# Attention's first three blocks of queries two heads at a step, with the mLSTM rows turned back within the first block

**Trace summary.** The page is one execution under the profiler, slowest core; times in us unless marked ns, Lnnn a source line. Parts: engine busy times, 40 slices in busy tenths (PEclk is TensorE's granted clock), DMA queues, the critical chain, the costliest instruction groups (busy, mean ns, idle before and its releaser), DMA issues. The chain is left out here.

```text
span 3691.8 us, 52589 instructions
## 1 busy us (share of the span) xinstructions
PE 3509.1 (95%) x19344; PEld 2986.9 (81%) x19344; DVE 1801.6 (49%) x3430; ACT 1283.3 (35%) x1860; POOL 510.8 (14%) x435
## 2 busy tenths in 40 slices
PE   8999789999999999999999999997999899879997
PEld 8966677888888887888888799997889689658885
DVE  6344499465666224444444543335445356554333
ACT  3244212366666332222222332222223333333232
POOL 0000104433333001111111010010100000111011
PEclk9999899999999999999999999998999989989998
DMA  3200223444455545666656422221222100112231
GB/s 138 75 23 7 74 69 124 144 146 173 173 188 185 191 144 177 190 193 199 191 190 191 131 89 94 86 92 66 97 81 75 52 1 2 40 68 101 88 101 59
DMA packets 115332, 415.97 MB, mean 113 GB/s; under 512 B 14080, under 2 KB 14208, under 8 KB 112896
## 3 DMA queue, kind: packets, MB, share of 16 engines
q1 hardware_dynamic: 75520, 279.90, 22.7%
q0 software_dynamic: 18944, 67.12, 6.2%
q10 hardware_dynamic: 20736, 67.12, 4.8%
HBM read 344.88 MB, written 69.21 MB: 112 GB/s over the span
## 5 line engine op out<-in xcount | busy, mean ns | idle before, releaser
L394 DVE TENSOR_TENSOR w_lo<-ring,w_hi 128x1024 fp32r<-128x1024 f32 x224 | 275.4, 1230 | 698.6 <-ACT w_hi L390 698.6
L182 DVE TENSOR_TENSOR w_lo<-ring,w_hi 128x1024 fp32r<-128x1024 f32 (+2 forms) x173 | 225.2, 1302 | 591.9 <-ACT w_hi L176 591.9
L390 ACT ACTIVATE w_hi<-ring 128x1024 fp32r<-128x1024 f32 x256 | 271.1, 1059 | 515.8 <-PE ps L443 488.7
L413 PE MATMUL ps<-hn_hi,w_hi 128*128 128x512 f32 x1024 | 409.8, 400 | 16.7 <-POOL w_lo L394 15.7
L413 PE MATMUL ps<-hn_lo,w_hi 128*128 128x512 f32 x1024 | 406.2, 397 | 0.0
L413 PE MATMUL ps<-hn_hi,w_lo 128*128 128x512 f32 x1024 | 404.4, 395 | 0.0
L443 PE MATMUL ps<-units_hi,w_hi 128*128 128x512 f32 x1024 | 399.1, 390 | 2.7 <-DVE units_lo L757 2.7
L443 PE MATMUL ps<-units_lo,w_hi 128*128 128x512 f32 x1024 | 399.1, 390 | 0.0
L443 PE MATMUL ps<-units_hi,w_lo 128*128 128x512 f32 x1024 | 398.9, 390 | 0.0
L176 ACT ACTIVATE w_hi<-ring 128x1024 fp32r<-128x1024 f32 (+2 forms) x173 | 193.2, 1117 | 418.6 <-PE ps L240 382.8
L240 PE MATMUL ps<-f_hn_hi,w_hi 128*128 128x264 f32 (+1 forms) x1056 | 283.5, 323 | 26.7 <-DVE f_hn_lo L816 26.3
(11 more groups left out here) (409 smaller groups left out, 6736.0 us busy)
## 6 DMA issues: line engine op xcount, KB each, us to landing
ring<-in_w_uv SPq DMA_DIRECT2D x256, 512.0 KB, 3.3
ring<-in_f_up SPq DMA_DIRECT2D x88, 512.0 KB, 3.2
expert_units<-scratch ACTq DMA_DIRECT2D x128, 256.0 KB, 2.5
gate_table<-peer ACTq DMA_DIRECT2D x16, 2048.0 KB, 7.2
peer<-gate_table POOLq DMA_DIRECT2D x32, 1024.0 KB, 7.8
peer<-expert_units POOLq DMA_DIRECT2D x128, 256.0 KB, 3.7
ring<-in_w_in SPq DMA_DIRECT2D x29, 512.0 KB, 3.2
ring<-in_w_late SPq DMA_DIRECT2D x25, 512.0 KB, 3.2
```

The source lines that it names most:

```text
L182: self.nc.vector.tensor_tensor(self.l[:, self.slot(k), 0:self.cols], e.ring[:, self.ring(k), 0:self.cols], self.h[:, self.slot(k), 0:self. ...
L390: A_(uh[:, slot(n)], e.ring[:, ring(n), 0:D], ACT.Copy).then_inc(e.hi_done, 1)
L394: ops.tensor_tensor(ul[:, slot(n)], e.ring[:, ring(n), 0:D], uh[:, slot(n)].bitcast(F32), ALU.subtract).then_inc(e.lo_done, 1)
L413: mm = M(e.ps[:, n % 2, :], u[:, slot(n), ch * P:(ch + 1) * P], x[part][:, ch, META:L], start=(ch == 0 and j == 0), stop=(ch == DC - 1 and ...
```

**Old kernel.**

| | before |
|---|---|
| time, median of 3 runs | 3691.36 us |
| profiled execution, its time | 3693.52 us |
| its span | 3691.8 us |
| granted TensorE clock, mean of the span | 0.971 |
| TensorE busy | 3509.1 us (95%) |
| VectorE busy | 1801.6 us (49%) |
| ScalarE busy | 1283.3 us (35%) |
| stretch 265 to 326 us (blocks one to three of attention): TensorE busy, clock | 55.61 of 61.00 us, 0.92 |

**Task.**

```python
# mLSTM, after the chunks: h is (B, L, heads, 128)
h = _rmsnorm(h, out_gain.reshape(M_HEADS, M_HEAD_DIM)).reshape(B, L, M_WIDTH)
h = h * jax.nn.sigmoid(o_pre.astype(f32))
...
# forgetting attention
for start in range(0, L, Q_BLOCK):
    end = min(start + Q_BLOCK, L)
    logits = jnp.einsum('bhtd,bhsd->bhts', qh[:, :, start:end], kh[:, :, :end]).astype(jnp.float32) * scale
    logits = logits + c[:, :, start:end, None] - c[:, :, None, :end]
    mask = np.arange(start, end)[:, None] >= np.arange(end)[None, :]
    logits = jnp.where(mask, logits, -jnp.inf)
    p = jax.nn.softmax(logits, axis=-1).astype(vh.dtype)
    outs.append(jnp.einsum('bhts,bhsd->bhtd', p, vh[:, :, :end]))
```

**Patch.** The 24 items of the first three blocks become 12 steps of two heads each; the 8 items of the last block stay single. A step scores both heads in two neighbouring PSUM banks, takes both maxima with one instruction, keeps both exponentials in separate parts of a row buffer (which now lies in the memory of the mLSTM's weights), turns both and evacuates both with one pair of instructions. The turned tiles of a pair of the first block share bank 4; from the second block on each head has a bank, 4 and 5. The mLSTM's back turns and gates, formerly in items 5, 7, 9 and 11, now lie in steps 2, 3 and 4, the norms in steps 1 and 2, the square root in step 0.

```diff
@@ class Heads, __init__ @@
-    BACK = {5: 0, 7: 1, 9: 2, 11: 3}
+    ROW = T - P + META
...
-        self.fp, self.fpT, self.mx = a.take(2, L), a.take(2, len(TB), P), a.take(2, 3)
+        self.fp = self.pt[:, 0, 0:4 * self.ROW].rearrange("p (n c) -> p n c", n=2)
+        self.fpT, self.mx = a.take(2, 2 * T), a.take(2, 3, 2)
         self.guard, self.den, self.ss, self.t, self.rec = (a.take(4, MH) for _ in range(5))
-        self.items = [(h, b) for b in range(4) for h in range(FH)]
+        self.items = [((h, h + 1), b) for b in range(3) for h in range(0, FH, 2)] + [((h,), 3) for h in range(FH)]
...
@@ orders @@
+        first, behind = {3: ("back", 1), 4: ("back", 3)}, {2: ("back", 0), 3: ("back", 2)}
         for n in range(-1, last + 1):
-            pe += [(x, m) for x, m in (("scores", n + 1), ("mix", n - 1), ("turn", n)) if 0 <= m < last]
+            pe += [("scores", n + 1)] * (n + 1 < last) + ([first[n]] if n in first else [])
+            pe += [(x, m) for x, m in (("mix", n - 1), ("turn", n)) if 0 <= m < last] + ([behind[n]] if n in behind else [])
             act += [(x, m) for x, m in (("soft", n + 1), ("evac", n)) if 0 <= m < last]
             dve += [(x, m) for x, m in (("max", n + 1), ("recip", n), ("scale", n)) if 0 <= m < last]
-            if n % 2 == 0 and n:
-                dve += [("out", n - 1)]
+            if n > 0 and self.items[n - 1][0][-1] % 2:
+                dve += [("out", self.pair(n - 1))]
             if n == -1:
                 pe += [("sum", MH - 1, 3)]
                 act += [("rows", MH - 1), ("square", MH - 1)]
                 dve += [("den", MH - 1)]
             if n == 0:
                 dve += [("inverse",), ("mean1",), ("mean2",)]
+                act += [("root",)]
             if n == 1:
-                act += [("root",)]
+                dve += [("unroot",), ("factor",), ("norm", 0), ("norm", 1)]
             if n == 2:
-                dve += [("unroot",), ("factor",)]
-            if 3 <= n < 3 + MH:
-                dve += [("norm", n - 3)]
-            if n in self.BACK:
-                pe += [("back", self.BACK[n])]
-            if n - 1 in self.BACK:
-                dve += [("gate", self.BACK[n - 1])]
+                dve += [("norm", 2), ("norm", 3), ("gate", 0)]
+            if n == 3:
+                dve += [("gate", 1), ("gate", 2)]
+            if n == 4:
+                dve += [("gate", 3)]
...
@@ place, row, turned @@
+    def pair(self, n):
+        return n if n < 12 else 12 + (n - 12) // 2
     def place(self, n):
-        h, b = self.items[n]
-        return h, b, TB[b][0], (n % 2) * 1024
+        hs, b = self.items[n]
+        return hs, b, TB[b][0], [(n % 2) * 1024 + i * WIDE for i in range(len(hs))]
+    def row(self, n, i):
+        return self.fp[:, n % 2, i * self.ROW:i * self.ROW + self.place(n)[2] + P]
+    def turned(self, n):
+        hs, b = self.items[n]
+        step, heads = (T if b else T // 2) if len(hs) == 2 else 2 * T, len(hs)
+        x = self.e.psf[:, 2048:2048 + heads * step].rearrange("p (i c) -> p i c", i=heads)
+        y = self.fpT[:, n % 2].rearrange("p (i c) -> p i c", i=heads)
+        return x, y
...
@@ pe @@
-                h, b, t0, base = self.place(step[1])
+                hs, b, t0, bases = self.place(step[1])
                 if step[1] >= 2:
                     self.after_act(pe, "soft", step[1] - 2)
                 elif step[1] == 0:
@@ -1905,38 +1926,48 @@
                 else:
                     self.after_act(pe, "nm", MH - 1)
                 end = t0 + P
-                for a, o in ((0, min(end, WIDE)), (WIDE, end)):
-                    if a < o:
-                        M(psf[:, base + a:base + o], self.qz[:, h, t0:end], z[:, (8 if h % 2 else 12) + h // 2, a:o],
-                          start=True, stop=False)
-                for a, o in ((t0, min(end, WIDE)), (WIDE, end)):
-                    if a < o:
-                        mm = M(psf[:, base + a:base + o], ident, e.c["above"][:, a - t0:o - t0], start=False, stop=True)
+                for h, base in zip(hs, bases):
+                    for a, o in ((0, min(end, WIDE)), (WIDE, end)):
+                        if a < o:
+                            M(psf[:, base + a:base + o], self.qz[:, h, t0:end],
+                              z[:, (8 if h % 2 else 12) + h // 2, a:o], start=True, stop=False)
+                    for a, o in ((t0, min(end, WIDE)), (WIDE, end)):
+                        if a < o:
+                            mm = M(psf[:, base + a:base + o], ident, e.c["above"][:, a - t0:o - t0], start=False,
+                                   stop=True)
             elif what == "turn":
                 n = step[1]
-                h, b, t0, _ = self.place(n)
+                hs, b, t0, _ = self.place(n)
                 self.after_dve(pe, "scale", n)
                 if n:
                     self.after_act(pe, "evac", n - 1)
                 else:
                     self.after_act(pe, "rows", 2)
-                for j in range(b + 1):
-                    at = TB[j][0]
-                    TR(psf[:, 2048 + j * P:2048 + (j + 1) * P], self.fp[:, n % 2, at:at + P], ident)
-                mm = TR(psf[0:META, 2048 + (b + 1) * P:2048 + (b + 2) * P], self.fp[:, n % 2, 0:META], ident)
+                if n == 4:
+                    self.after_dve(pe, "gate", MH - 1)
+                x, _ = self.turned(n)
+                for i in range(len(hs)):
+                    row = self.row(n, i)
+                    for j in range(b + 1):
+                        at = TB[j][0]
+                        TR(x[:, i, j * P:(j + 1) * P], row[:, at:at + P], ident)
+                    mm = TR(x[0:META, i, (b + 1) * P:(b + 2) * P], row[:, 0:META], ident)
             elif what == "mix":
                 n = step[1]
-                h, b, _, _ = self.place(n)
+                hs, b, _, _ = self.place(n)
+                pair = self.pair(n)
                 self.after_act(pe, "evac", n)
-                if n >= 4:
-                    self.after_dve(pe, "out", (n - 4) | 1)
+                if pair >= 2:
+                    self.after_dve(pe, "out", pair - 2)
                 else:
                     self.after_act(pe, "rows", MH - 1)
-                o = ps[FD * (h % 2):FD * (h % 2) + FD, 6 + n // 2 % 2, 0:P]
-                for j in range(b + 2):
-                    rows, src = (P, j) if j <= b else (META, 4)
-                    mm = M(o, self.vf[0:rows, src, h * FD:(h + 1) * FD], self.fpT[0:rows, n % 2, j], start=(j == 0),
-                           stop=(j == b + 1))
+                _, y = self.turned(n)
+                for i, h in enumerate(hs):
+                    o = ps[FD * (h % 2):FD * (h % 2) + FD, 6 + pair % 2, 0:P]
+                    for j in range(b + 2):
+                        rows, src = (P, j) if j <= b else (META, 4)
+                        mm = M(o, self.vf[0:rows, src, h * FD:(h + 1) * FD], y[0:rows, i, j * P:(j + 1) * P],
+                               start=(j == 0), stop=(j == b + 1))
...
@@ act @@
-                ins = A_(self.fp[:, n % 2, 0:t0 + P], psf[:, base:base + t0 + P], ACT.Exp, bias=self.mx[:, n % 2, 0:1],
-                         accum_out=self.mx[:, n % 2, 1:2])
+                for i, base in enumerate(bases):
+                    ins = A_(self.row(n, i), psf[:, base:base + t0 + P], ACT.Exp, bias=self.mx[:, n % 2, 0, i:i + 1],
+                             accum_out=self.mx[:, n % 2, 1, i:i + 1])
             else:
                 n = step[1]
-                h, b, _, _ = self.place(n)
+                hs, b, _, _ = self.place(n)
                 self.after_pe(act, "turn", n)
                 if n >= 2:
                     self.after_pe(act, "mix", n - 2)
-                A_(self.fpT[:, n % 2, 0:b + 1], psf[:, 2048:2048 + (b + 1) * P].rearrange("p (j t) -> p j t", t=P),
-                   ACT.Copy)
-                ins = A_(self.fpT[0:META, n % 2, b + 1], psf[0:META, 2048 + (b + 1) * P:2048 + (b + 2) * P], ACT.Copy)
+                x, y = self.turned(n)
+                A_(y[:, :, 0:(b + 1) * P], x[:, :, 0:(b + 1) * P], ACT.Copy)
+                ins = A_(y[0:META, :, (b + 1) * P:(b + 2) * P], x[0:META, :, (b + 1) * P:(b + 2) * P], ACT.Copy)
...
@@ dve @@
-                ins = V.tensor_reduce(self.mx[:, n % 2, 0:1], psf[:, base:base + t0 + P], AX.X, ALU.max, negate=True)
+                x = psf[:, bases[0]:bases[0] + t0 + P] if len(hs) == 1 else ps[:, 2 * (n % 2):2 * (n % 2) + 2, 0:t0 + P]
+                ins = V.tensor_reduce(self.mx[:, n % 2, 0, 0:len(hs)], x, AX.X, ALU.max, negate=True)
             elif what == "recip":
                 n = step[1]
+                k = len(self.items[n][0])
                 self.after_act(dve, "soft", n)
-                ins = V.reciprocal(self.mx[:, n % 2, 2:3], self.mx[:, n % 2, 1:2])
+                ins = V.reciprocal(self.mx[:, n % 2, 2, 0:k], self.mx[:, n % 2, 1, 0:k])
             elif what == "scale":
                 n = step[1]
```

(34 more changed lines are left out.)

**Predicted.** TensorE was taken to bound attention; 1.9 and 1 us gained against 1.5 us for gates were summed to 1.5 us less, 5.5 with the clock's 4 us (4 in 10), about 3 on average: 3688.5 us, range 3682 to 3694.

**Outcome.** Run time stayed within half a per cent, down by 0.29%.

The kernel after the change takes 3683.47 us (median of 9 runs, 3678.95 to 3686.04) against 3693.61 us before (median of 9 runs, 3689.03 to 3699.45). The ratio is 0.9971, 95% interval 0.9963 to 0.9980, so 7 to 14 us less, 10.1 us by the medians.

What follows compares the result with a forecast made beforehand.

Steps and rivals of the forecast that it cites:

- TensorE holds the kernel here, with almost no reserve: In attention after the mLSTM heads, TensorE was taken as the limit, with only about 0.12 us an item truly waiting for VectorE.
- Blocks two and three give 0.12 us a head, 1.9 us, by the wait for VectorE going away: In attention's second and third blocks, the true wait for VectorE was counted as gone: 16 heads times 0.12 us, 1.9 us.
- The first block gives nothing but the shorter wait: In attention's first block TensorE was already the limit, so the only gain was the shorter stall around the square root's table loads.
- The wait of 2.05 us falls to about 1.5 us, 1 us gained in all: TensorE's wait for ScalarE's evacuation around the square root's table loads: 2.05 us to 1.5 us, 1 us gained in all.
- The gates cost 1.5 us: Crowded gates delay the second pair of back turns and the second block's first turn through bank 5: perhaps 1.5 us lost.
- The three terms: 1.9 us from blocks two and three, 1 us from the stall, against 1.5 us for gates; summed to 1.5 us less.
- If the clock stays up, 4 us; 4 chances in 10: After the table-load stall, a shorter wait might leave TensorE's clock up, saving some 4 us more; chance 4 in 10.

**Why the prediction was right in direction and range, and too small.**

The kernel became faster: 3683.47 us against 3693.61 us, by the median runs, where 3688.5 us was forecast in a range of 3682 to 3694 us. The measured time lies in the range. The gain did not come near: about 3 us were forecast, 10.1 us measured. The likeliest outcome by the forecast was "within 0.2%" (83 in 100); measured were 0.29%, interval 0.20 to 0.37%, the outcome that had been given 12 in 100. That the time lies in the range is in part luck: the forecast started from 3691.36 us, the median of three runs, and the nine runs gave 3693.61. The same 10.1 us taken from 3691.36 would be 3681.2 us, just below the range.

**The main cause.** Attention became 8.99 us shorter, 96.14 to 87.15 us, for three reasons. The lengths are those of the profiled executions.

- Steps of two heads need less time on TensorE and wait less. With an exponential in place of the square root in both kernels (the root left out, its table loads with it), the clock stays up in both, and attention took 90.10 us with single items and 85.97 us with pairs: 4.13 us. The moved back turns and gates are in this sum.
- TensorE's wait behind the square root's table loads fell from 2.05 to 1.11 us: 0.94 us.
- Before the change the clock fell at the end of that wait and TensorE spent about 10 us at 1.2 GHz; after it, none. Taking the table loads out saved 6.04 us before and 1.18 us after, of which the waits are 2.05 and 1.11 us. What is left, 8.99 - 4.13 - 0.94 = 3.92 us, is the clock's.

The clock's part is not due to the shorter wait alone. With the wait put back to 1.92 us in the kernel with pairs, by spare copies ahead of the root, the clock fell again but came back after 3.4 us, and attention took 89.50 us: 0.81 us of longer waiting and 1.5 us of clock. So of the 3.92 us, 1.5 us hang on the clock not falling at all; the other 2.4 us stay won even when it falls, because the low stretch is a third as long with pairs. So the steps of two heads are the main cause: with almost the old wait and a fallen clock they keep 96.14 - 89.50 = 6.64 of the 8.99 us, and the rest, 2.35 us, hangs on the wait. What in the pairs brings the clock back sooner no run separated: steps of two heads also reach the second block, with its wider scores, sooner, and the back turns stand elsewhere.

**Point by point.**

- "TensorE holds the kernel here, with almost no reserve": right. After the change the gap ahead of the turns is 0.17 us, which stands there without any wait, in 8 of the 12 steps of two heads; it is more at the first turn, at the gate, and in two steps at the change to the third block (0.19 and 0.32 us).
- "Blocks two and three give 0.12 us a head, 1.9 us, by the wait for VectorE going away": the mechanism was right and the term too small. A pair takes 4.04 us in the second block where two items took 4.46, and 5.13 where they took 5.50 in the third: 0.42 and about 0.37 us a pair, 3.2 us for the eight. The 0.24 us of waits a pair went as forecast. The rest lies in TensorE's change from scores to mix. Before, 0.89 us passed from a head's first score load to the mix; for two heads it is 1.57 us and not 1.78 (292.87 to 294.44 us), since a pair goes from scores to mix once. I had counted the matmuls as unchanged and so all of TensorE's time as unchanged.
- "The first block gives nothing but the shorter wait": this step failed. With the table loads out and the clock up in both kernels, single items ran 1.71 us apart and the first pair took 2.96 us, 0.46 us less than two items. The saving of the other blocks was there too, about 1.8 us if all four pairs save as much (an estimate). I had taken the gap of 0.17 us, which stands there without any wait, as a sign that nothing but matmuls was left to save.
- "The wait of 2.05 us falls to about 1.5 us, 1 us gained in all": the wait fell further, to 1.11 us, and its gain was 0.94 us. That this is close to 1 us is luck: a wait of 1.5 us would have given 0.55.
- "The gates cost 1.5 us": 0.81 and 1.34 us of idle, 2.0 us net of the ordinary gap ahead of the turn. Right place, a quarter too small.
- The three terms were added up to 1.5 us less; 1.9 + 1 - 1.5 is 1.4.
- Left out of the sum were the changes of block. The 3.2 and 1.8 us of the steps less 2.0 us for the gates make 3.0 of the 4.13 us. The rest, 1.1 us, is about what the waits for VectorE come to where the blocks change (an estimate from these gaps): single items, with the table loads out, have gaps of 0.71, 0.52, 0.44 and 0.50 us ahead of turns at the changes to the second and third block, and pairs, but for the gate, 0.18 and 0.32 us.
- "If the clock stays up, 4 us; 4 chances in 10": it stayed up in the profiled execution, and the term was 3.92 us. The odds are not refuted by this, as the wait became shorter than I had taken it to be. With one spare copy in front, which made it 1.61 us, close to the forecast, the clock passed that wait but fell later, right behind the two waits for gates, and this cost 1.65 us.
- For that term the Trainium skill, page "TensorE: Matmul & The Clock Gate", section "Terms", has a simpler estimate: time at the lower level times one half. For the 10.2 us at the lower level that estimate would be 5.1 us. The runs give 3.92 us, and the measurement decides: single items ran 2.76 us apart at the lower level and 1.71 us apart at full clock, a factor of 1.6 and not of 2.

With the clock up, the forecast came to 5.5 us, and attention gave 8.99. The clock and the shorter wait were forecast at 4 and 1 us and measured at 3.92 and 0.94. The mis-sized term is what the pairs bring by themselves, gates deducted: 1.9 - 1.5 = 0.4 us by the forecast, 4.13 us with the clock equal in both. The forecast counted only the wait for VectorE as saved and took TensorE's own time as fixed.

**What to carry to other kernels.**

Where small matmuls of different shape follow each other, doing two heads at a step can be worth more than the wait it hides: here each change from scores to mix that was saved gave TensorE about 0.2 us, in time that the profile calls busy. Read a busy share together with the granted clock, and look for the wait that stands just ahead of a low stretch: a wait of 2 us cost 6 us here. When waits are moved about, look at the granted clock behind the new ones too: in one kernel it fell right behind two waits of 0.81 and 1.35 us. That they caused it is not shown, as nearly the same two left the clock up after the change.

**What the runs showed of the hardware.**

- How long TensorE stays at 1.2 GHz after a wait depends on what runs then: 10.2 us in both kernels with single items (waits of 2.05 and 2.09 us), 3.4 us in all three with pairs in which it fell (waits of 1.92 and 2.44 us behind the tables, and behind the two for gates). I had expected one length for all. Each is one trace.
- The clock did not always fall at the same distance from the wait. Before the change it fell while TensorE still waited: it was 0.90 over the microsecond from 275 us and 0.50 from 276 us on, and the mix started at 276.07 us. Behind the mix that had waited 1.92 us, at 277.12 us, it stayed at 1.00 until about 279.3 us (0.67 over the microsecond from 279 us).
- With spare work ahead of the root a wait of 1.61 us left the clock up, and it fell behind waits of 0.81 and 1.35 us some microseconds later; in the kernel after the change 1.11, 0.81 and 1.34 us left it up. No single length of wait, among those tried, tells the outcomes apart.
